# The last projection's final four weight tiles by row half, with the first half's finish beside the second

## The edit

The last of the eleven steps is taken out of the loop. Its tiles 0 to 3 run as before. Its tiles 4 to 7 run first for row half 0 and then once more for row half 1, with the same matmuls in all; a new semaphore tells when row half 0 is complete. ScalarE and VectorE take the banks in a new order, VectorE finishes row half 0 (sum, power on GpSimd, multiply and add) before it takes the last two banks, and all eight blocks are finished on VectorE. ScalarE's scaling and GpSimd's additions at the end are gone. The blocks are stored in order 0 to 7.

```diff
--- before.py
+++ after.py
@@ -367,12 +367,11 @@
         sm = names("ssm", "conv_in", "conv", "tanh", "xbc", "cb_done", "dt_exp", "dt_ln", "dt_x", "acs", "cols", "rb_cleared", "xs_psum",
                    "xs_out", "cb_psum", "sel", "bcast", "seg", "exp", "m_ready", "y_psum", "y_out",
                    "gated", "ss", "rstd", "yn", "y_tr", "y_high", "y_low")
-        ff = names("ffn", "acc", "taps", "gelu", "hidden", "split", "sq", "rs", "scaled", "normed", "fin", "fin_pool")
-
-
-        tail_banks = ((0, 1, 4, 5), (2, 3, 6, 7))
-
-        BY_DVE, BY_POOL = (0, 1, 2, 3, 4), (5, 6, 7)
+        ff = names("ffn", "acc", "taps", "gelu", "hidden", "split", "sq", "rs", "scaled", "first_rows", "fin")
+
+
+        ACT_TAIL = (0, 1, 4, 5, 2, 3, 6, 7)
+        DVE_TAIL = (4, 5, 0, 1, 3, 2, 7, 6)
 
         def start(eng, *groups):
 
@@ -449,9 +448,8 @@
                 for j in range(8):
                     load(T_DOWN + j, rows_of[:, bass.ds(i, 1), j % 4, j // 4, :], (1, TILE), i, 8)
 
-            for b in (0, 1, 5, 2, 3, 6, 4, 7):
-                mine = BY_POOL if b in BY_POOL else BY_DVE
-                sp.wait_ge(ff["fin_pool" if b in BY_POOL else "fin"], mine.index(b) + 1)
+            for b in range(8):
+                sp.wait_ge(ff["fin"], b + 1)
                 t, g = b // 4, b % 4
                 sp.dma_start(out[t * P:(t + 1) * P, g * 512:(g + 1) * 512],
                              x[:, t, g * 512:(g + 1) * 512]).then_inc(stored, 16)
@@ -1013,22 +1011,45 @@
                     if j == 4:
                         pe.wait_ge(ff["taps"], UP_GROUPS + 2)
                     ready(T_DOWN + j, i, 8)
-                    wh, wl = whi(T_DOWN + j, i, 8), wlo(T_DOWN + j, i, 8)
                     for t in range(TT):
-                        ah = hidh[:, chunk // 2, chunk % 2, t * P:(t + 1) * P]
-                        al = hidl[:, chunk // 2, chunk % 2, t * P:(t + 1) * P]
-                        for k in range(2):
-                            to = banks[4 * t + 2 * half + k]
-                            first = isinstance(i, int) and i == 0 and chunk == 0
-                            w = slice(k * 512, (k + 1) * 512)
-                            nc.tensor.matmul(to, ah, wh[:, w], start=first, stop=False, skip_group_check=True)
-                            nc.tensor.matmul(to, ah, wl[:, w], start=False, stop=False, skip_group_check=True)
-                            last = nc.tensor.matmul(to, al, wh[:, w], start=False, stop=True, skip_group_check=True)
+                        last = down_rows(i, j, t)
                     last.then_inc(tiles_used, 1)
 
+            def down_rows(i, j, t):
+
+                chunk, half = j % 4, j // 4
+                wh, wl = whi(T_DOWN + j, i, 8), wlo(T_DOWN + j, i, 8)
+                ah = hidh[:, chunk // 2, chunk % 2, t * P:(t + 1) * P]
+                al = hidl[:, chunk // 2, chunk % 2, t * P:(t + 1) * P]
+                for k in range(2):
+                    to = banks[4 * t + 2 * half + k]
+                    first = isinstance(i, int) and i == 0 and chunk == 0
+                    w = slice(k * 512, (k + 1) * 512)
+                    nc.tensor.matmul(to, ah, wh[:, w], start=first, stop=False, skip_group_check=True)
+                    nc.tensor.matmul(to, ah, wl[:, w], start=False, stop=False, skip_group_check=True)
+                    last = nc.tensor.matmul(to, al, wh[:, w], start=False, stop=True, skip_group_check=True)
+                return last
+
+            def last_down_step(i):
+
+                for j in range(4):
+                    if j in (0, 2):
+                        pe.wait_ge(ff["split"], i * 2 + (j // 2 + 1))
+                    ready(T_DOWN + j, i, 8)
+                    for t in range(TT):
+                        last = down_rows(i, j, t)
+                    last.then_inc(tiles_used, 1)
+                for j in range(4, 8):
+                    ready(T_DOWN + j, i, 8)
+                    last = down_rows(i, j, 0)
+                last.then_inc(ff["first_rows"], 1)
+                for j in range(4, 8):
+                    down_rows(i, j, 1).then_inc(tiles_used, 1)
+
             down_step(0)
-            with pe.Fori(1, FC // 4) as i:
+            with pe.Fori(1, FC // 4 - 1) as i:
                 down_step(i)
+            last_down_step(FC // 4 - 1)
 
 
         @block.scalar
@@ -1449,19 +1470,17 @@
             for j in range(8 - LEAD):
                 split(T_DOWN + 8 * (FC // 4 - 1) + j)
 
-            for part in range(2):
-                act.wait_ge(tiles_used, T_END - 4 * (1 - part))
-                for n, b in enumerate(tail_banks[part]):
-                    if n == 2:
-                        act.wait_ge(ff["scaled"], 4 * part + 2)
-                    nc.scalar.activation(hTh[:, 2 * b:2 * b + 2, :].rearrange("p c n -> p (c n)"), banks[b], ACT.Square,
-                                         accum_out=small[:, b:b + 1]).then_inc(ff["sq"], 1)
-
-            act.wait_ge(rstd_done, 7)
-            act.wait_ge(ff["scaled"], 8)
-            for b in BY_POOL:
-                t, cols = b // 4, slice(b % 4 * 512, (b % 4 + 1) * 512)
-                nc.scalar.activation(nx[:, t, cols], nx[:, t, cols], ACT.Copy, scale=rstd[:, t:t + 1]).then_inc(ff["normed"], 1)
+            for n, b in enumerate(ACT_TAIL):
+                if n == 0:
+                    act.wait_ge(tiles_used, T_END - 4)
+                if n == 4:
+                    act.wait_ge(ff["first_rows"], 1)
+                if n == 6:
+                    act.wait_ge(tiles_used, T_END)
+                if n in (2, 5, 7):
+                    act.wait_ge(ff["scaled"], n)
+                nc.scalar.activation(hTh[:, 2 * b:2 * b + 2, :].rearrange("p c n -> p (c n)"), banks[b], ACT.Square,
+                                     accum_out=small[:, b:b + 1]).then_inc(ff["sq"], 1)
 
 
         @block.vector
@@ -2056,21 +2075,30 @@
                 split(T_DOWN + 8 * (FC // 4 - 1) + j)
 
             dve.wait_ge(gain_in, 48)
-            for part in range(2):
-                dve.wait_ge(tiles_used, T_END - 4 * (1 - part))
-                for n, b in enumerate(tail_banks[part][2:] + tail_banks[part][:2]):
-                    if n == 2:
-                        dve.wait_ge(ff["sq"], 4 * part + 2)
-                    t, cols = b // 4, slice(b % 4 * 512, (b % 4 + 1) * 512)
-                    v.tensor_tensor(nx[:, t, cols], banks[b], gbc[:, cols], ALU.mult).then_inc(ff["scaled"], 1)
-            dve.wait_ge(ff["sq"], 8)
-            v.reduce_sum(ss[:, 0:2], small[:, 0:8].rearrange("p (t g) -> p t g", t=TT), axis=AX.X).then_inc(ff["rs"], 1)
-            dve.wait_ge(ff["scaled"], 8)
-            dve.wait_ge(rstd_done, 7)
-            for b in BY_DVE:
+            def output_rows(t, squared):
+
+                dve.wait_ge(ff["sq"], squared)
+                v.reduce_sum(ss[:, t:t + 1], small[:, 4 * t:4 * t + 4], axis=AX.X).then_inc(ff["rs"], 1)
+                dve.wait_ge(ff["scaled"], squared)
+                dve.wait_ge(rstd_done, 7 + t)
+                for g in range(4):
+                    cols = slice(g * 512, (g + 1) * 512)
+                    v.scalar_tensor_tensor(x[:, t, cols], nx[:, t, cols], rstd[:, t:t + 1], x[:, t, cols],
+                                           ALU.mult, ALU.add).then_inc(ff["fin"], 1)
+
+            for n, b in enumerate(DVE_TAIL):
+                if n == 0:
+                    dve.wait_ge(tiles_used, T_END - 4)
+                if n == 4:
+                    dve.wait_ge(ff["first_rows"], 1)
+                if n == 6:
+                    output_rows(0, 6)
+                    dve.wait_ge(tiles_used, T_END)
+                if n in (2, 5, 7):
+                    dve.wait_ge(ff["sq"], n)
                 t, cols = b // 4, slice(b % 4 * 512, (b % 4 + 1) * 512)
-                v.scalar_tensor_tensor(x[:, t, cols], nx[:, t, cols], rstd[:, t:t + 1], x[:, t, cols],
-                                       ALU.mult, ALU.add).then_inc(ff["fin"], 1)
+                v.tensor_tensor(nx[:, t, cols], banks[b], gbc[:, cols], ALU.mult).then_inc(ff["scaled"], 1)
+            output_rows(1, 8)
 
 
         @block.gpsimd
@@ -2175,11 +2203,11 @@
                 chain.enter(i - 1, 2)
                 split_hidden(i, True)
             chain.leave(FC // 4 - 1)
-            reciprocal_roots(2, 2, D, ff["rs"], 1, rstd_done)
-            for n, b in enumerate(BY_POOL):
-                t, cols = b // 4, slice(b % 4 * 512, (b % 4 + 1) * 512)
-                pool.wait_ge(ff["normed"], n + 1)
-                g_.tensor_tensor(x[:, t, cols], x[:, t, cols], nx[:, t, cols], ALU.add).then_inc(ff["fin_pool"], 1)
+            for t in range(TT):
+                one = slice(t, t + 1)
+                pool.wait_ge(ff["rs"], t + 1)
+                chain.done(g_.tensor_scalar(rstd[:, one], ss[:, one], 1.0 / D, EPS, ALU.mult, ALU.add))
+                g_.tensor_tensor(rstd[:, one], rstd[:, one], nhalf[:, one], ALU.pow).then_inc(rstd_done, 1)
 
 
 def kernel(**inputs):
```

## The program it belongs to

```python
def rms_norm(x, w):
    xf = x.astype(jnp.float32)
    y = xf * lax.rsqrt(jnp.mean(xf * xf, axis=-1, keepdims=True) + NORM_EPS)
    return (y * w.astype(jnp.float32)).astype(x.dtype)
...
        gate, up = jnp.split(u, [FFN_HIDDEN], axis=-1)
        f = (jax.nn.gelu(gate, approximate=True) * up) @ w_ffn_down[l]
        x = x + rms_norm(f, ln_ffn_post[l])
    return x
```

## Where the time went without the edit

| | before |
|---|---|
| median of 3 runs | 1946.12 us (1945.59 to 1946.55) |
| the profiled execution's own time | 1948.01 us |
| its span, first to last instruction | 1945.8 us |
| PE busy | 1849.9 us (95%) |
| DVE busy | 1110.3 us (57%) |
| ACT busy | 894.3 us (46%) |
| POOL busy | 151.2 us (8%) |
| mean granted TensorE clock | 0.981 |

### Profiler output for the unedited kernel

The page is one execution under the profiler, slowest core; times in us unless marked ns, Lnnn a source line. Parts: engine busy times, 40 slices in busy tenths (PEclk is TensorE's granted clock), DMA queues, the critical chain, the costliest instruction groups (busy, mean ns, idle before and its releaser), DMA issues.

```text
span 1945.8 us, 35153 instructions
## 1 busy us (share of the span) xinstructions
PE 1849.9 (95%) x13112; PEld 1704.0 (88%) x13112; DVE 1110.3 (57%) x1575; ACT 894.3 (46%) x1347; POOL 151.2 (8%) x177
## 2 busy tenths in 40 slices
PE   6899999989999997999999996999999999999997
PEld 5799998779889775999999886999999999988885
DVE  5556665545665655665555555566666666644444
ACT  5454554444445444454343445444544454433333
POOL 1001110000011000000000000010000000033322
PEclk9899999989999998999999998999999999999999
DMA  6455555635454454456555454666666666655553
GB/s 210 142 154 154 151 155 173 193 99 173 141 152 141 137 161 146 130 154 185 155 148 159 144 184 129 191 191 193 193 193 194 194 193 190 193 185 188 191 188 117
DMA packets 234789, 324.24 MB, mean 167 GB/s; under 512 B 12272, under 2 KB 170116, under 8 KB 234080
## 3 DMA queue, kind: packets, MB, share of 16 engines
q1 hardware_dynamic: 233296, 317.63, 53.0%
q0 software_dynamic: 1136, 4.58, 0.7%
q10 hardware_dynamic: 288, 1.09, 0.1%
HBM read 321.14 MB, written 2.11 MB: 166 GB/s over the span
## 4 chain that ended last, share of the span: by engine, by line
PE 90%; DVE 4%; ACT 3%; issue 2%; DMA 1%; POOL 0%; ACTq 0%; DVEq 0%
PE bank L472 16%; PE bank L474 16%; PE bank L473 16%; PE bank L480 7%; PE bank L482 7%; PE bank L481 7%; PE bank L507 3%; PE bank L1024 3%; PE bank L1026 3%; PE bank L1025 3%; PE scores L507 3%; PE bank L510 1%; PE scores L1026 1%; PE scores L1025 1%; PE scores L1024 1%
## 5 line engine op out<-in xcount | busy, mean ns | idle before, releaser
L1481 DVE TENSOR_TENSOR w_low<-raw,w_high 128x1024 fp32r<-128x1024 f32 x603 | 739.7, 1230 | 708.2 <-ACT w_high L1048 707.5
L1048 ACT CAST w_high<-raw 128x1024 fp32r<-128x1024 f32 x603 | 630.8, 1050 | 781.9 <-PE bank L474 422.1
L472 PE MATMUL bank<-hT_high,w_high 128*128 128x256 f32 x2672 | 749.5, 281 | 9.6 <-DVE sum_squares L1824 3.9
L474 PE MATMUL bank<-hT_high,w_low 128*128 128x256 f32 x2672 | 742.4, 278 | 0.0
L473 PE MATMUL bank<-hT_low,w_high 128*128 128x256 f32 x2672 | 742.2, 278 | 0.0
L472 PEld LDWEIGHTS bank<-hT_high,w_high 128*128 128x128 f32 x2672 | 504.2, 189 | 14.3 <-issue 13.7
L473 PEld LDWEIGHTS bank<-hT_low,w_high 128*128 128x128 f32 x2672 | 504.4, 189 | 1.1 <-issue 1.0
L474 PEld LDWEIGHTS bank<-hT_high,w_low 128*128 128x128 f32 x2672 | 504.0, 189 | 0.0
L480 PE MATMUL bank<-w_high,yT_high 128*128 128x512 f32 x384 | 153.4, 399 | 2.1 <-POOL yT_low L2099 2.1
L482 PE MATMUL bank<-w_high,yT_low 128*128 128x512 f32 x384 | 151.9, 396 | 0.0
L481 PE MATMUL bank<-w_low,yT_high 128*128 128x512 f32 x384 | 151.8, 395 | 0.0
(11 more groups left out here) (270 smaller groups left out, 1968.1 us busy)
## 6 DMA issues: line engine op xcount, KB each, us to landing
raw<-in_w_up SPq DMA_DIRECT2D x176, 512.0 KB, 3.5
raw<-in_w_in SPq DMA_DIRECT2D x88, 512.0 KB, 3.7
raw<-in_w_down SPq DMA_DIRECT2D x88, 512.0 KB, 4.4
raw<-in_w_swa SPq DMA_DIRECT2D x72, 512.0 KB, 3.7
raw<-in_w_c SPq DMA_DIRECT2D x50, 512.0 KB, 3.8
raw<-in_w_mlao SPq DMA_DIRECT2D x32, 512.0 KB, 4.2
raw<-in_w_swao SPq DMA_DIRECT2D x32, 512.0 KB, 4.2
raw<-in_w_out SPq DMA_DIRECT2D x32, 512.0 KB, 3.7
```

What stands on the lines that cost most here:

```text
L472: nc.tensor.matmul(to, h, act_h[:, chunk, :], start=first, stop=False, skip_group_check=True)
L474: return nc.tensor.matmul(to, l, act_h[:, chunk, :], start=False, stop=last, skip_group_check=True)
L1048: nc.scalar.copy(whi(tile, i, n), raw[s][:, :]).then_inc(high_made, 1)
L1481: v.tensor_tensor(wlo(tile, i, n), raw[s][:, :], whi(tile, i, n).bitcast(F32), ALU.subtract).then_inc(low_made, 1)
```

## A guess before measuring

TensorE was taken to bound the kernel up to 1931.83 us, leaving 14.0 us that can move. Savings of 1.0 + 3.7 + 0.5 = 5.2 us gave a forecast of 1940.9 us, range 1939.3 to 1942.5 us.

## Measured

New time over old: 0.9967, so close to no change.

The changed kernel took 1939.14 us (median of 6 runs, 1938.8 to 1941.33) against 1946.46 us for the kernel before in 6 runs (1945.59 to 1947.13). The ratio is 0.9967 with a 95% interval of 0.9955 to 0.9978: faster by 0.33%, between 0.22% and 0.45%. The medians differ by 7.3 us, the ratio says 6.4 us (4.3 to 8.8 us): four runs of the changed kernel took 1938.8 to 1939.22 us and two took 1941.26 and 1941.33 us, so the median lies in the lower group, and the mean of the six is 1939.77 us.

The account below looks back on a forecast made before the run.

Parts of the forecast that it names:

- the direction: Whole kernel: faster by over 0.2% (below 1942.2 us) at 0.82, within 0.2% at 0.15, slower at 0.03.
- the sum: Whole kernel: savings of 1.0, 3.7 and 0.5 us after TensorE's end, together 5.2 us.
- VectorE's additions fall by 3.7 us: Final additions after TensorE's end: four with GpSimd idle take 2.75 us instead of five in 6.42 us, 3.7 us less.
- Four of the five took 1744 ns because GpSimd ran beside them: VectorE's final additions before: four slowed to 1744 ns beside GpSimd's; the same instruction takes 746 ns with GpSimd idle.
- The first half fits beside TensorE, with no slack: Row half 0's additions end near 1931.9 us, level with TensorE's end, delaying the second half by at most 0.1 us.
- TensorE waits because it leaves its loop early: TensorE's last step: longer straight code stalls it; 6 us lost would give 1947 us; no own chance, slower overall 0.03.
- the squares: After TensorE's end: two right-hand banks remain to square instead of four, so the sums are ready 1.0 us earlier.
- the stores: End of the kernel: one store instead of two follows the last addition, put at 0.5 us less.
- everything up to TensorE's end was taken as fixed at 1931.83 us: Before the last matmul's end: TensorE bounds the kernel and keeps all its matmuls, so only the 14.0 us afterwards can move.

## Looking back

### Why the direction was right and the sum near, and the median just outside the range

**The main cause.** The changed kernel is faster because the work after TensorE's last matmul fell from 14.0 to 8.4 us. By the two profiles, the 5.6 us are: squares after TensorE's end, 2.65 to 1.47 us (1.2 us less); sum and power, 1.34 to 1.17 us (0.2 us); VectorE's final additions, 6.42 to 2.74 us (3.7 us), since four of the eight now run beside TensorE and none beside GpSimd; from the last addition to the end, 3.56 to 2.99 us (0.6 us). Run again on another occasion the changed kernel took 1940.84 us against 1946.22 us, and its stretch after TensorE's end was 8.3 us.

**"VectorE's additions fall by 3.7 us": right, measured 3.68 us, in two parts.** With all eight blocks on VectorE and stored in order, and nothing else changed, its additions took 5.39 us instead of 6.42 us, and the work after TensorE's end fell by 1.2 us to 12.8 us. So 1.0 us of the 3.7 comes from taking GpSimd away, though VectorE then does three additions more; the other 2.7 us are the four additions that now run beside TensorE.

**"Four of the five took 1744 ns because GpSimd ran beside them": the cause is shown, the count was three.** The trace has 750 and 744 ns for the first two and 1755, 1744 and 1745 ns for the other three. The term of 3.7 us is a difference of totals and does not hang on the count. When two GpSimd additions that write an unused buffer were put beside VectorE's last four, the four took 4.77 us instead of 2.74 us, 1.0 us more for each GpSimd addition. The same price fits the kernel before: five additions at 0.67 us and three turns of 1.0 us are 6.4 us. The Trainium skill, page "SBUF — State Buffer", section "Who interferes with whom", says that a VectorE instruction with two SBUF inputs contends with a GpSimd instruction that reads SBUF, that the lock on the shared ports is exclusive, and that the order of issue decides who blocks. These traces agree with it: in that run the GpSimd addition that started 0.03 us ahead of VectorE's took 1260 ns and VectorE's 1783 ns, and the next one, which started while VectorE was at work, took 1708 ns. Sharing the additions with GpSimd therefore saved nothing: each of its three cost VectorE 1.0 us, where VectorE does such a block itself in 0.67 us.

**"The first half fits beside TensorE, with no slack": right, with 0.12 us of slack.** I had put its end at 1931.9 us, 0.07 us after TensorE's end. It came at 1930.61 us, 0.12 us before TensorE's end at 1930.73 us, since two banks were squared and scaled in 1.41 us and the power of one column took 0.57 us. TensorE did not stall on the last weight tile: its low part was ready at 1922.05 us, TensorE came to that tile near 1923.8 us (six matmuls of 0.23 us ahead of the end of row half 0), and the busy time of TensorE is 1849.6 us against 1849.9 us. That this overlap is needed is shown by undoing TensorE's order alone: the work after its end grew to 12.3 us and the kernel took 1944.81 us, against 1945.91 us for the kernel before. Leaving row half 0's additions until after TensorE's end made the work there 10.5 us, so having those four additions beside TensorE is worth 2.1 us of it, less than their own 2.7 us: when they come late they hide row half 1's power (1.1 us back), but all eight stores then follow each other and the end comes 3.5 instead of 3.0 us after the last addition (0.5 us more). The times show less of it, 0.4 us by the medians and 1.2 us by the ratios of the two kernels on one chip, within their spread; the 2.1 us rest on the profile.

**The rival, "TensorE waits because it leaves its loop early": it did not come.** With its last step taken out of the loop and nothing else changed, the kernel took 1945.69 us against 1945.91 us, and the work after TensorE's end stayed at 14.0 us. Nor did TensorE's work grow in the changed kernel: from an addition near 764 us to its last matmul it took 1167.3 us, before 1167.5 us.

**What missed: the median, 1939.14 us, lies 0.16 us below the range of 1939.3 to 1942.5 us.** The mean of the same six runs, 1939.77 us, lies inside it. Of the terms, the squares (1.0 forecast, 1.2 measured) and the stores (0.5 and 0.6) were a little small, and the shorter power (0.2) was left out, 0.4 us together. The stores came out near by luck in part: the reason given was that one store instead of two follows the last addition, but with all eight blocks on VectorE, where also only one follows, the end still came 3.4 us after it (3.6 us before). It is 2.9 to 3.0 us in the four profiles in which row half 1's four stores stand by themselves behind a pause, and 3.4 to 3.5 us in the two in which eight follow each other. Why was not tested.

The step that failed is the other one: everything up to TensorE's end was taken as fixed at 1931.83 us. In six other profiles, all with the same matmuls, it lay at 1928.74, 1928.9, 1929.82, 1930.22, 1930.28 and 1930.38 us, and with the loop left whole at the earliest of them. The profiled execution of before, at 1931.83 us, was the latest of all. 31 runs of the unchanged kernel spread from 1942.95 to 1948.23 us. The scatter arises early, where nothing was edited. The tile x, the sixteen additions of an earlier projection (first and last start us behind the durations), of before and of the changed kernel:

```profile
L1675 DVE TENSOR_TENSOR x<-bank,x x16: 678/686/693, 322.9 to 764.3; 128x512 f32<-128x512 f32 x16
```

```profile
L1694 DVE TENSOR_TENSOR x<-bank,x x16: 680/686/693, 322.1 to 763.4; 128x512 f32<-128x512 f32 x16
```

So 0.8 of the 1.1 us by which the changed kernel's TensorE ended earlier was there at 322 us, and 0.9 us at 764 us. From the start of the last of these sixteen additions to TensorE's last matmul all eight profiles took the same time within half a microsecond, 1167.0 to 1167.5 us (before 1167.5, changed 1167.3 us). The down projection, where the edit lies, starts at 1686 us. The 0.8 us were there at 78 us already; the chain of waits of before, of the changed kernel and of the kernel with only the loop changed:

```profile
77.95 2.36 DVE w_low L1481 x2
...
77.16 2.36 DVE w_low L1500 x2
...
75.86 2.36 DVE w_low L1482 x2
```

With only the loop changed the first of the sixteen additions began at 318.0 us, 4.9 us ahead of before, and only 2.1 us of that were there at 76 us; a group of 18 matmuls behind it begins at 106.73 instead of 111.64 us. In between, the granted TensorE clock differs (views by windows, first of the kernel before, then of the kernel with only the loop changed; the clock is the third value from the end):

```profile
80.00:100.00 20.00, 16.20 (x99) 15.81 (x100) 12.08 (x23) 9.18 (x17) 0.00 (x0) 0.66 0.39 118
```

```profile
80.00:100.00 20.00, 18.16 (x141) 17.70 (x141) 12.63 (x22) 11.77 (x20) 0.00 (x0) 0.91 0.43 132
```

These are means over a stretch that holds both levels, 1.2 and 2.4 GHz. Windows of 2 us show TensorE idle from 78 to 80 us before and from 76 to 78 us in the other kernel. Then the clock was 0.50 (1.2 GHz) from 80 to 92 us before and only from 78 to 82 us in the other, and 1.00 from 94 and from 84 us on. Before and changed hardly differ between 80 and 100 us (0.66 and 0.68).

The sum forecast 5.2 us; against the two medians' 7.3 us it looks small, against the 5.6 us of the profiles and the 5.4 us of the repeated comparison it does not. In the profiles the rest is scatter from ahead of the edit. That the same holds for the medians' 7.3 us is likely, not proved: the interval of the repeated ratio, 0.9957 to 0.9981, would still admit a gain of up to 8.4 us.

### What to carry to other kernels

When the last projection ends a kernel, order its last tiles so that one part of the output is complete early, and put that part's whole finish beside the remaining matmuls; what counts is only what is left behind the last matmul. Don't split additions of two SBUF operands between VectorE and GpSimd: price them as one queue, with GpSimd's the dearer. Before giving a range for a change of 0.3%, look at how far the unchanged kernel's own runs lie apart, and compare profiles from a point just ahead of the edit and not from the start of the span.

### What the runs showed of the hardware

- A GpSimd addition of 128x512 float32 held a VectorE scalar_tensor_tensor up for 1.0 us each time. Its own recorded time was 1.26 us where it started first and 1.71 us where it started while VectorE's was at work.
- With all eight blocks on VectorE its additions took 743 to 751 ns with the DMA engines 95% busy with the stores of earlier blocks (1934.0 to 1938.1 us), against 746 to 752 ns for the same instruction near 1190 us with no transfer under way. The Trainium skill, page "SBUF — State Buffer", section "Who interferes with whom", states that DMA never contends with a compute engine, and these additions agree.
- The power on GpSimd took 0.71 us for two columns and 0.55 to 0.57 us for one, and 0.94 us for one where VectorE's additions ran beside it (row half 0's additions moved behind TensorE's end).
